# Extra TensorE products behind the last mixes of a hybrid decoder layer on eight cores

## Chip, cores and metric

One Trainium2 chip, all eight NeuronCores, one launch. Each core computes 64 of the 512 tokens; nothing is exchanged between cores. The time is device microseconds of the slowest core, as the median of the timed runs; lower is better.

## What is computed

The reference is a decoder layer with D = 1024, 512 tokens and float32 throughout: attention (native sparse plus sliding window), a projection, a residual, and then an expert network that picks 16 experts for each of 8 heads, out of 16384. The last third of the time belongs to the latter and the final norm:

```
def chunk(args):
    hc, ec, gc = args
    uc = u[ec]
    act = jax.nn.gelu(jnp.einsum('cd,ced->ce', hc, uc))
    vc = v[ec]
    return jnp.einsum('ce,ced->cd', (gc * act), vc)
...
h = h + peer_ffn(rms_norm(h, ln2_g[l]), ...)
return rms_norm(h, lnf_g)
```

## The kernel before

The kernel is written in Bass: one program for each engine, waits on semaphores by hand, and so a fixed order on each engine.

A core's 64 tokens are two waves of 32. In the expert stage the 128 partitions hold 32 tokens x 4 (a partition row is one token and one of four heads, or, for the residual and the output, one token and a quarter of its 1024 columns). There are 64 tiles (`TILES`): tiles 0 to 31 belong to wave 0, tiles 32 to 63 to wave 1. For tile n:

- POOL issues an indirect DMA (`gather`, line 939) that fetches for each partition one expert row of u and v, 2048 floats, into one of nine slots. `free_slot(n)` makes it wait until the mix that last read that slot is done. The last four tiles (`SPLIT = 4`) are fetched as halves: first four gathers of u halves, then four of v halves, each with a semaphore of its own (`u_got`, `v_got`).
- DVE (`dot`, line 1162) multiplies u with the token's activations and sums; ScalarE takes the GELU (line 833); DVE scales it with the gate (`weights`, line 1174); ScalarE spreads the weight over a diagonal (line 838, `spread_set`). ScalarE's spread of tile n waits for mix n - 4 (its buffer has four places).
- PE (`mix`, line 637) waits for `spread_set` and for the rows of v and then adds the tile to the wave's sum: four products of 128x32 by 128x256, one for each quarter of the columns, into PSUM bank 0 or 1 (`MIX_BANK`). A profile shows each product as two records, so a mix has eight.

The end of wave 1 stands behind mix 63. ScalarE squares the sum of the mixes and adds it up over a quarter (`square_f`, line 843). PE adds the four quarters of a token with one product of 128x128 by one column (`sum_f`, line 644). DVE makes the mean of it (line 1002), POOL the root (line 890), DVE the result (line 1270), and SP writes it to HBM (line 303). Wave 0 does the same during tiles 33 to 52.

At its start the kernel has 12 products of zeros, 128x128 by 128 columns (`WARM_UPS`, line 454), ahead of the first real work. PSUM bank 4 is last read long before mix 55.

Of the kernel before, what the change touches and what calls it, by code (L numbers as in the profile page):

```python
# [24 lines left out]
P = 128  # L25
# [23 lines left out]
TILES = PAIRS * TOPK  # L49
RING = 9  # L50
SPLIT = 4
WARM_UPS = 12
OUT_PARTS = 2
BATCH = 1
STEPS = 12
# [68 lines left out]
def program(nc, w, out):  # L124
# [36 lines left out]
    ident = small[:, small_at["ident"]]  # L161
# [71 lines left out]
    ps = ctx.enter_context(nc.psum_tensor("ps", [P, 8, 512], F32))  # L233
# [28 lines left out]
    H_SUM_BANK, HT_BANK, H_REP_BANKS = (3, 7), (4, 5), ((0, 4), (1, 7))  # L262
    PQ_BANK, PQT_BANK, PS_BANK = (0, 2), (4, 5), (3, 4, 6, 3)
    MIX_BANK, F_SUM_BANK = (0, 1), 2
    H_COL, F_COL = (3, 6), (9, 12)
    wave_tokens = lambda i: slice(i * WT, (i + 1) * WT)
    comp = bank(COMP_BANK)
# [30 lines left out]
    with ctx, nc.Block() as block:  # L298
# [54 lines left out]
        def _(pe):  # L353
# [49 lines left out]
            def turn(n):  # L403
                wave, kind, g, width = step_of(n)
                pe.wait_ge(S["scaled"], n + 1)
                if n >= 2:
                    pe.wait_ge(S["pT_kept"], n - 1)
                for c in range(width // P):
                    mm = pe.transpose(turned_ps(n)[:, c, :], probs[:, n % P_RING, c * P:(c + 1) * P], ident)
                mm.then_inc(S["p_turned"], 1)  # L410
# [6 lines left out]
            def weigh(s):  # L417

                wave, kind, width = pair_of(s)
                pe.wait_ge(S["pT_kept"], 2 * s + 2)  # L420
                if s == 3:
                    pe.wait_ge(S["oT_kept"], 2)
                chunks = width // P
                for c in range(chunks):
                    for g in range(2):
                        at = (g * HD, P + g * HD, 2 * P)[kind]
                        mm = pe.matmul(out_ps(wave, kind, g), vals[:, TT - chunks + c, at:at + HD], probsT[:, (2 * s + g) % 4, c, :],
                                       start=(c == 0 and kind != 1), stop=(kind == 2 and c == chunks - 1))
                mm.then_inc(S["weighed"], 1)

            def weigh_compressed(wave):

                pe.wait_ge(S["cT_kept"], 1)
                for g in range(2):
                    mm = pe.matmul(out_ps(wave, 0, g), vc[:, g, :], cprobsT[:, 2 * wave + g, :], start=False, stop=True)
                mm.then_inc(S["attended"], 1)

            def project_out(wave, b):

                if b == PAIRS:  # L440
                    pe.wait_ge(wo_in, 16)
                    pe.wait_ge(S["oT_kept"], 1 + 2 * wave)
                if b == 0:
                    pe.wait_ge(S["oT_kept"], 2 + 2 * wave)
                for c in range(4):
                    mm = pe.matmul(ps[c * WT:(c + 1) * WT, OUT_BANK, 0:QUARTER], oT[:, b, wave_tokens(wave)],
                                   wo[:, b, c * QUARTER:(c + 1) * QUARTER], start=(b == PAIRS), stop=(b == PAIRS - 1))
                if b == PAIRS - 1:
                    mm.then_inc(S["out_made"], 1)


            pe.wait_ge(S["zeroed"], 1)
            for _ in range(WARM_UPS):
                pe.matmul(ps[:, SPREAD_BANK, 0:P], zeros, zeros, start=True, stop=True)
# [24 lines left out]
            for k in range(KD):  # L479
                pe.wait_ge(q_in[k], 16)  # L480
                for g in range(2):
                    mm = pe.matmul(ps[g * OWN:(g + 1) * OWN, Q_BANK, :], x_own[:, k, :], w_q[:, k, g * HALF:(g + 1) * HALF],  # L482
                                   start=(k == 0), stop=(k == KD - 1))
# [91 lines left out]
            def turn_h(wave):  # L575
                pe.wait_ge(S["res_added"], wave + 1)
                for b in range(2):
                    mm = pe.transpose(ps[:, HT_BANK[wave], b * P:(b + 1) * P], h2[:, wave, b * P:(b + 1) * P], ident)
                mm.then_inc(S["h_turned"], 1)

            def peer_queries(wave, i):

                pe.wait_ge(wq_in[2 * i], 16)
                pe.wait_ge(wq_in[2 * i + 1], 16)
                if i == 0:
                    pe.wait_ge(S["hT_kept"], wave + 1)
                elif wave == 0:
                    pe.wait_ge(S["h_spread"], 2)
                for b in range(2):
                    for c in range(4):  # L590
                        for hh in range(4):
                            mm = pe.matmul(ps[hh * WT:(hh + 1) * WT, PQ_BANK[wave], 0:256], hT[:, b, c * WT:(c + 1) * WT],  # L592
                                           wq[2 * i + hh // 2][:, 2 * c + b, hh % 2 * 256:hh % 2 * 256 + 256],
                                           start=(b == 0 and c == 0), stop=(b == 1 and c == 3))
                mm.then_inc(S["pq_made"], 1)

            def peer_scores(wave, i):
                at = 2 * wave + i
                pe.wait_ge(S["pq_kept"], at + 1)
                for c in range(2):  # L600
                    mm = pe.transpose(ps[:, PQT_BANK[wave], c * P:(c + 1) * P], q_rows[:, c * P:(c + 1) * P], ident)
                mm.then_inc(S["pq_turned"], 1)
                pe.wait_ge(S["pqT_kept"], at + 1)
                if at == 0:
                    pe.wait_ge(S["h_mean"], 1)
                for c in range(2):
                    for hh in range(4):
                        mm = pe.matmul(ps[hh * WT:(hh + 1) * WT, PS_BANK[at], c * NK:(c + 1) * NK],
                                       q_peer[:, c, hh * WT:(hh + 1) * WT], keys[:, 4 * i + hh, c, :],
                                       start=True, stop=True)  # L610
                mm.then_inc(S["s_made"], 1)

            def sum_h(wave):
                col = H_COL[wave]
                pe.wait_ge(S["h_squared"], wave + 1)
                pe.matmul(ps[:, H_SUM_BANK[wave], 0:1], pairsum, stat[:, col:col + 1], start=True, stop=True).then_inc(S["h_summed"], 1)
# [10 lines left out]
            def start_mix(wave):  # L627
                if wave:
                    pe.wait_ge(S["h_spread"], 4)
                pe.matmul(ps[:, MIX_BANK[wave], 0:QUARTER], ident, h2[:, wave, :], start=True, stop=False)  # L630

            def mix(n):
                wave = n // (TILES // 2)
                pe.wait_ge(S["spread_set"], n + 1)
                got_v(pe, n)
                for c in range(4):
                    mm = pe.matmul(ps[c * WT:(c + 1) * WT, MIX_BANK[wave], 0:QUARTER], spread[:, n % 4, :],  # L637
                                   v_part(n)[:, c * QUARTER:(c + 1) * QUARTER], start=False, stop=(n % (TILES // 2) == TILES // 2 - 1))
                mm.then_inc(S["mixed"], 1)

            def sum_f(wave):
                col = F_COL[wave]
                pe.wait_ge(S["f_squared"], wave + 1)
                pe.matmul(ps[:, F_SUM_BANK, 0:1], pairsum, stat[:, col:col + 1], start=True, stop=True).then_inc(S["f_summed"], 1)
# [18 lines left out]
            for n in range(TILES):  # L663
                mix(n)
                if n == 0:
                    turn(10)
                    turn(11)
                if n == 1:
                    weigh(5)
                    weigh_compressed(1)  # L670
                if n == 2:
                    pe.wait_ge(S["gated"], 1)
                    project_out(1, PAIRS)
                    project_out(1, PAIRS + 1)
                    project_out(1, PAIRS + 2)
                if n == 3:
                    project_out(1, PAIRS + 3)
                    project_out(1, 0)
                    project_out(1, 1)
                if n == 4:  # L680
                    project_out(1, 2)
                    project_out(1, 3)
                if n == 5:
                    turn_h(1)
                if n == 6:
                    peer_queries(1, 0)
                if n == 7:
                    sum_h(1)
                    peer_scores(1, 0)
                if n == 9:  # L690
                    send_h(1)
                if n == 11:
                    peer_queries(1, 1)
                if n == 12:
                    peer_scores(1, 1)
                if n == 15:
                    start_mix(1)
                if n == TILES // 2 + 3:
                    sum_f(0)
            sum_f(1)  # L700

        @block.scalar
# [702 lines left out]
```

## Time and profile before

| | us |
|---|---|
| median of 3 timed runs | 318.73 |
| lowest and highest of them | 318.54, 318.95 |
| the profiled execution, its own time | 316.72 |
| its longest span, core 4 | 314.9 |
| PE busy, core 4 | 184.3 |
| DVE busy, core 4 | 179.4 |
| POOL busy, core 4 | 104.2 |
| ScalarE busy, core 4 | 104.4 |

The span runs from the first to the last instruction of a core; the execution's own time has some 2 us more around it. Lines such as L637 are lines of the kernel before. The granted clock is the share of TensorE's full clock of 2.4 GHz that a stretch had.

### The profile page before, as it was taken

How to read it: one execution, taken by the hardware profiler on the slowest of the kernel's cores; microseconds unless marked ns; L12 is line 12 of the kernel's file. 1: busy time of each engine (PE TensorE's matmuls, PEld its weight loads, DVE VectorE, ACT ScalarE, POOL GpSimd, SP SyncE). 2: the span in 40 equal slices, each digit the busy share in tenths (PEclk: the TensorE clock that was granted, in tenths of full speed). 3: DMA queues.
4: the chain of work that ended last, by engine and by line, in shares of the span. 5: the costliest groups of instructions: out<-in, count | busy, mean ns of one | idle time of the engine just before them, and what ended most of it. 6: DMA issues, size and time to landing. Idle time of an engine off the chain costs nothing.

```text
span 314.9 us, 4296 instructions; the slowest of 8 cores (310.9 to 314.9 us)
## 1 busy us (share of the span) xinstructions
PE 184.3 (59%) x1524; PEld 94.9 (30%) x1524; DVE 179.4 (57%) x524; ACT 104.4 (33%) x259; POOL 104.2 (33%) x93
## 2 busy tenths in 40 slices
PE   7799999999977673923950564056333324232250
PEld 6588897446444441411410110001000000000010
DVE  1756470076299755588379778957453534535530
ACT  3758073167322731111360331063212152211210
POOL 0101313424015135721350686075555323353000
PEclk9599999999999999585785555555555555555555
DMA  6999999999996989999999999999999999999950
GB/s 172 307 335 343 339 331 324 344 304 339 325 323 205 287 275 306 334 343 335 341 336 349 313 288 334 339 348 332 339 347 338 337 341 340 285 330 336 303 221 17
DMA packets 15285, 97.52 MB, mean 310 GB/s; under 512 B 1696, under 2 KB 2208, under 8 KB 6432
## 3 DMA queue, kind: packets, MB, share of 16 engines
q0 software_dynamic: 9792, 67.11, 64.0%
q1 hardware_dynamic: 5472, 30.14, 29.3%
q8 instruction: 12, 0.20, 0.3%
q14 instruction: 9, 0.07, 0.1%
HBM read 96.98 MB, written 0.26 MB: 309 GB/s over the span
## 4 chain that ended last, share of the span: by engine, by line
PE 34%; DMA 29%; DVE 16%; issue 11%; ACT 6%; POOL 2%; SPq 1%; POOLq 0%; DVEq 0%; ACTq 0%
DMA wo<-in_uv,expert 24%; PE ps L592 4%; DVE wo L1162 4%; DVE v_rows L1162 3%; PE ps L637 3%; DMA v_rows<-in_uv,expert 3%; PE ps L367 3%; PE ps L375 3%; PE ps L376 3%; PE ps L482 2%; DMA r<-in_xT 2%; ACT act_out L833 2%; PE ps L489 2%; PE ps L400 2%; PE ps L624 2%
## 5 line engine op out<-in xcount | busy, mean ns | idle before, releaser
L637 PE MATMUL ps<-v_rows,rstd_b 128*32 128x256 f32 x304 | 36.5, 567 | 62.9 <-ACT rstd_b L838 52.9
L939 POOL DMA_INDIRECT v_rows<-in_uv,expert x36 | 44.1, 1226 | 57.4 <-PE ps L637 44.2
L1162 DVE CUSTOM_DVE_ANT_0 v_rows<-v_rows,r 128x1024 f32<-128x1024 f32 x38 | 46.5, 1224 | 23.0 <-DMA v_rows<-in_uv,expert 22.5
L637 PE MATMUL ps<-wo,rstd_b 128*32 128x256 f32 x208 | 27.2, 614 | 50.1 <-ACT rstd_b L838 49.8
L833 ACT ACTIVATE act_out<-act_in,stat 128x1 f32<-128x1 f32 x64 | 18.9, 295 | 112.6 <-DVE act_in L1162 112.6
L939 POOL DMA_INDIRECT wo<-in_uv,expert x24 | 30.1, 1256 | 41.9 <-PE ps L637 34.8
L1162 DVE CUSTOM_DVE_ANT_0 wo<-wo,r 128x1024 f32<-128x1024 f32 x26 | 31.9, 1225 | 16.1 <-DMA wo<-in_uv,expert 15.2
L637 PEld LDWEIGHTS ps<-v_rows,rstd_b 128*32 128x32 f32 x304 | 7.7, 131 | 89.1 <-ACT rstd_b L838 84.6
L1174 DVE SCALAR_TENSOR_TENSOR wgt<-act_out,rgsum,gate 128x1 f32<-128x1 f32 x64 | 14.0, 220 | 32.1 <-ACT act_out L833 31.6
L838 ACT ACTIVATE rstd_b<-own,wgt 128x32 f32<-128x32 f32 x64 | 20.6, 321 | 20.4 <-DVE wgt L1174 19.0
L637 PEld LDWEIGHTS ps<-wo,rstd_b 128*32 128x32 f32 x208 | 5.2, 138 | 71.7 <-ACT rstd_b L838 68.2
L592 PE MATMUL ps<-r 128*32 128x256 f32 x256 | 17.5, 426 | 0.8 <-issue 0.8
L890 POOL TENSOR_TENSOR stat<-stat,half 128x1 f32<-128x1 f32 x4 | 2.5, 634 | 39.3 <-DVE stat L1002 39.3
L375 PE MATMUL ps<-x_lo,k_hi 128*128 128x512 f32 (+1 forms) x40 | 15.5, 395 | 0.0
L376 PE MATMUL ps<-x_hi,k_lo 128*128 128x512 f32 (+1 forms) x40 | 15.4, 392 | 0.0
L367 PE MATMUL ps<-x_hi,k_hi 128*128 128x512 f32 (+1 forms) x40 | 11.8, 408 | 3.5 <-ACT x_hi L743 3.5
L592 PEld LDWEIGHTS ps<-r 128*32 128x32 f32 x256 | 9.5, 123 | 8.8 <-issue 5.1
L720 ACT ACTIVATE r<-r,nmin 128x512 f32<-128x512 f32 (+1 forms) x12 | 7.7, 649 | 7.6 <-DVE nmin L1016 7.5
L385 PE MATMUL ps<-v_hi,x_hi 128*128 128x256 f32 (+2 forms) x32 | 9.9, 310 | 0.0
L386 PE MATMUL ps<-v_lo,x_hi 128*128 128x256 f32 (+2 forms) x32 | 9.5, 298 | 0.0
L387 PE MATMUL ps<-v_hi,x_lo 128*128 128x256 f32 (+2 forms) x32 | 9.5, 297 | 0.0
L367 PEld LDWEIGHTS ps<-x_hi,k_hi 128*128 128x128 f32 x40 | 7.7, 205 | 5.4 <-ACT x_hi L743 4.0
(180 smaller groups left out, 332.0 us busy)
## 6 DMA issues: line engine op xcount, KB each, us to landing
r<-in_wq SPq DMA_DIRECT2D x4, 2048.0 KB, 22.7
r<-in_w_q SPq DMA_DIRECT2D x8, 512.0 KB, 13.9
r<-in_w SPq DMA_DIRECT2D x2, 2048.0 KB, 16.8
wo<-in_w_out SPq DMA_DIRECT2D x1, 4096.0 KB, 18.8
r<-in_xT SPq DMA_DIRECT2D x8, 256.0 KB, 7.4
k_raw<-in_w_k SPq DMA_DIRECT2D x3, 512.0 KB, 9.1
r<-in_w_v SPq DMA_DIRECT2D x1, 1376.0 KB, 14.7
keys<-in_keys SPq DMA_DIRECT2D x1, 1024.0 KB, 17.8
```

Source lines behind the costliest of these rows:

```text
L367: pe.matmul(dst, k_hi[:, n % 2, k, :], x_hi[:, k, cols], start=(k == 0), stop=False)
L375: pe.matmul(dst, k_hi[:, n % 2, b, :], x_lo[:, b, cols], start=False, stop=False)
L376: mm = pe.matmul(dst, k_lo[:, n % 2, b, :], x_hi[:, b, cols], start=False, stop=(b == KD - 1))
L385: pe.matmul(dst, x_hi[:, k, ts], v_hi[:, k, 0:width], start=(k == 0), stop=False)
L386: pe.matmul(dst, x_hi[:, k, ts], v_lo[:, k, 0:width], start=False, stop=False)
L592: mm = pe.matmul(ps[hh * WT:(hh + 1) * WT, PQ_BANK[wave], 0:256], hT[:, b, c * WT:(c + 1) * WT], wq[2 * i + hh // 2][:, 2 * c + b, hh % 2 ...
L637: mm = pe.matmul(ps[c * WT:(c + 1) * WT, MIX_BANK[wave], 0:QUARTER], spread[:, n % 4, :], v_part(n)[:, c * QUARTER:(c + 1) * QUARTER], sta ...
L833: act.activation(act_out[:, n:n + 1], act_in[:, n:n + 1], ACT.Gelu_apprx_tanh, scale=stat[:, col:col + 1]).then_inc(S["geluded"], 1)
L838: act.activation(spread[:, n % 4, :], diag, ACT.Copy, scale=wgt[:, n:n + 1]).then_inc(S["spread_set"], 1)
L939: pool.indirect_dma_start(rows, None, table, bass.IndirectOffsetOnAxis(ap=at, axis=0)).then_inc(got, 16)
L1162: dve.tensor_tensor_reduce(u_part(n), u_part(n), h_reps[n // (TILES // 2)], 1.0, 0.0, ALU.mult, ALU.add, act_in[:, n:n + 1]).then_inc(S["d ...
L1174: dve.scalar_tensor_tensor(out=wgt[:, cols], in0=act_out[:, cols], scalar=rgsum[:, i:i + 1], in1=gate[:, i, s:s + BATCH], op0=ALU.mult, op ...
```

## The change

One constant names how many of the last mixes are followed by extra products, one the bank that they write. Behind each of mixes 55 to 62 PE takes three products of the identity with itself, 128x128 by 128 columns, into bank 4, and behind mix 63 two more, ahead of `sum_f(1)`. They carry no wait and raise no semaphore, and nobody reads the bank after them.

```diff
@@ -50,6 +50,7 @@
 WARM_UPS = 12
+LAST_WARM = 8
 OUT_PARTS = 2
@@ -262,6 +263,7 @@
     MIX_BANK, F_SUM_BANK = (0, 1), 2
+    IDLE_BANK = 4
     H_COL, F_COL = (3, 6), (9, 12)
@@ -697,6 +699,11 @@
                 if n == TILES // 2 + 3:
                     sum_f(0)
+                if TILES - 1 > n >= TILES - 1 - LAST_WARM:
+                    for _ in range(3):
+                        pe.matmul(ps[:, IDLE_BANK, 0:P], ident, ident, start=True, stop=True)
+            for _ in range(2):
+                pe.matmul(ps[:, IDLE_BANK, 0:P], ident, ident, start=True, stop=True)
             sum_f(1)
```

The order of PE's products at the end, before the change. `v_got0` to `v_got3` are the landings of the last four v halves, that is of mixes 60 to 63; `rows_got5` is that of mix 59.

```order
L637 MATMUL ps<-v_rows,rstd_b 32x256 [waits rows_got5,s_spread_set]
L637 MATMUL ps<-v_rows,rstd_b 32x256 x3
L637 MATMUL ps<-v_rows,rstd_b 32x256 [waits v_got0,s_spread_set]
L637 MATMUL ps<-v_rows,rstd_b 32x256 x3
L637 MATMUL ps<-v_rows,rstd_b 32x256 [waits v_got1,s_spread_set]
L637 MATMUL ps<-v_rows,rstd_b 32x256 x3
L637 MATMUL ps<-wo,rstd_b 32x256 [waits v_got2,s_spread_set]
L637 MATMUL ps<-wo,rstd_b 32x256 x3
L637 MATMUL ps<-wo,rstd_b 32x256 [waits v_got3,s_spread_set]
L637 MATMUL ps<-wo,rstd_b 32x256 x3
L644 MATMUL ps<-stat,own 128x1 [waits s_f_squared]
```

The same place with the change, from mix 60 on (L639 is `mix`, L704 and L706 are the new products, L646 is `sum_f`):

```order
L704 MATMUL ps<-small 128x128 x3
L639 MATMUL ps<-v_rows,rstd_b 32x256 [waits v_got0,s_spread_set]
L639 MATMUL ps<-v_rows,rstd_b 32x256 x3
L704 MATMUL ps<-small 128x128 x3
L639 MATMUL ps<-v_rows,rstd_b 32x256 [waits v_got1,s_spread_set]
L639 MATMUL ps<-v_rows,rstd_b 32x256 x3
L704 MATMUL ps<-small 128x128 x3
L639 MATMUL ps<-wo,rstd_b 32x256 [waits v_got2,s_spread_set]
L639 MATMUL ps<-wo,rstd_b 32x256 x3
L704 MATMUL ps<-small 128x128 x3
L639 MATMUL ps<-wo,rstd_b 32x256 [waits v_got3,s_spread_set]
L639 MATMUL ps<-wo,rstd_b 32x256 x3
L706 MATMUL ps<-small 128x128 x2
L646 MATMUL ps<-stat,own 128x1 [waits s_f_squared]
```

Three products now stand between each of these mixes and the next one's waits, and two between mix 63 and the final sum. The order on the other engines is as before.

## Rows read from the trace of the kernel before

**Rows 1.** Spans and granted clock of the cores
```profile
core 0: 314.5 us, clock 0.689
core 1: 314.4 us, clock 0.697
...
core 4: 314.9 us, clock 0.715
```

**Rows 2.** Windows of core 4: length, busy us (instructions) by engine, clock, DMA share, GB/s
```profile
core 4: us, PE busy (x) PEld busy (x) DVE busy (x) ACT busy (x) POOL busy (x), PEclk, DMA share, GB/s
180.00:300.00 120.00, 44.02 (x326) 8.56 (x322) 69.34 (x178) 32.13 (x94) 53.29 (x42) 0.50 0.99 329
```

**Rows 3.** Timeline of core 4, its last 30 us: start, length, engine, line
```profile
285.79 0.94 POOL L939 DMA_INDIRECT wo<-in_uv,tail  x1 [0.30 <-issue]
...
291.63 1.08 PE L637 MATMUL ps<-v_rows,rstd_b 128*32 128x256 f32 x8 [1.81 <-ACT rstd_b L838]
...
294.80 1.08 PE L637 MATMUL ps<-v_rows,rstd_b 128*32 128x256 f32 x8 [2.09 <-ACT rstd_b L838]
...
302.15 1.08 PE L637 MATMUL ps<-v_rows,rstd_b 128*32 128x256 f32 x8 [6.27 <-DMA v_rows<-in_uv,tail]
...
303.43 1.08 PE L637 MATMUL ps<-v_rows,rstd_b 128*32 128x256 f32 x8 [0.20 <-DMA v_rows<-in_uv,tail]
...
304.69 1.08 PE L637 MATMUL ps<-wo,rstd_b 128*32 128x256 f32 x8 [0.17 <-DMA wo<-in_uv,tail]
...
305.95 1.08 PE L637 MATMUL ps<-wo,rstd_b 128*32 128x256 f32 x8 [0.18 <-DMA wo<-in_uv,tail]
307.09 0.38 ACT L843 ACTIVATE r<-ps 128x256 f32<-128x256 f32 x1 [4.18 <-PE ps L637]
...
307.62 0.59 PE L644 MATMUL ps<-stat,own 128*128 128x1 f32 x2 [0.58 <-ACT r L843]
```

**Rows 4.** Core 4: warm-ups, then products at full level (93, 133, 153 us) and lower (146)
```profile
L454 PE MATMUL ps<-vals x24: 274/421/582, 1.0 to 6.1; 128*128 128x128 f32 x24
...
1.04 5.30 PE L454 MATMUL ps<-vals 128*128 128x128 f32 x24 [1.04 <-DVE vals L1177]
...
93.47 1.98 PE L624 MATMUL ps<-r,own 128*128 128x512 f32 x4
...
133.79 0.38 PE L616 MATMUL ps<-stat,own 128*128 128x1 f32 x2
...
146.81 1.08 PE L637 MATMUL ps<-wo,rstd_b 128*32 128x256 f32 x8 [10.45 <-ACT rstd_b L838]
147.81 3.78 PE L624 MATMUL ps<-r,own 128*128 128x512 f32 x4
...
153.08 0.64 PE ps L637 x8
```

**Rows 5.** Core 4: a mix of the chain of waits, then windows of PE with the granted clock
```profile
126.50 1.08 PE ps L637 x8
...
132.00:133.00 1.00, 1.00 (x20) 0.85 1.04 344
...
136.00:137.00 1.00, 0.35 (x8) 1.00 0.91 311
...
139.00:140.00 1.00, 0.00 (x0) 0.56 0.99 295
```

**Rows 6.** The same windows of core 2
```profile
123.00:124.00 1.00, 0.20 (x4) 0.81 0.86 262
...
127.00:128.00 1.00, 1.00 (x26) 0.99 0.97 303
```

**Rows 7.** Timelines: mix 61 of core 0, mix 60 of core 1, mix 60 of core 2
```profile
302.96 1.08 PE L637 MATMUL ps<-v_rows,rstd_b 128*32 128x256 f32 x8 [1.01 <-DMA v_rows<-in_uv,tail]
...
301.65 1.08 PE L637 MATMUL ps<-v_rows,rstd_b 128*32 128x256 f32 x8 [7.02 <-DMA v_rows<-in_uv,tail]
...
296.98 1.08 PE L637 MATMUL ps<-v_rows,rstd_b 128*32 128x256 f32 x8 [5.49 <-DMA v_rows<-in_uv,tail]
```

## The prediction

> **What bounds the kernel now.** First the cores: core 4 has the longest span (314.9 us), cores 0 and 1 are within 0.5 us of it [rows 1], so what is added must be added on all three before it can be called hidden. Then the stretches of core 4: from 180 us to 300 us the DMA engines are busy 0.99 of the time at 329 GB/s, the granted TensorE clock is 0.50 throughout (1.2 GHz, the lower of its two levels), and PE works 44 of 120 us [rows 2]. The gathered expert rows set that pace. What the change touches comes at the end of it. In order of time on core 4 [rows 3]: mixes 58 and 59 start at 291.63 and 294.80 us, released by ScalarE's spread weights after 1.8 and 2.1 us of idle PE, and the three before them are like them. Mix 60 then waits 6.27 us for the landing of its v half, and mixes 60 to 63 start at 302.15, 303.43, 304.69 and 305.95, each ended by a landing of its own: the spacing of 1.27 us is that of the landings, not of PE's work, which is 1.08 us each. Behind mix 63 (ends 307.03) nothing is covered any more: square on ScalarE, final sum on PE (0.59 us), mean on DVE, root on POOL, result on DVE, output DMA. So the time is bound by the landings up to 305.95 and by that chain after it. PE is 0.2 us from being the limit between the landings: anything on PE above that is late.
>
> **The change part by part.** It adds 8 x 3 + 2 products of 128x128 by 128 columns, all into a bank that nobody reads. No instruction moves on another engine, no wait is added.
>
> One product's price. The 12 warm-ups at the start have the same form. Their 24 records (two for each) took 5.30 us, 0.44 us for one product, with a record every 0.22 us. That is the pace of the lower level: four records of 128x512 take 3.78 us there, 0.24 for each 128 columns, and 1.98 us at the full one [rows 4]. So three cost 1.3 us at the lower level and some 0.65 us at the full one (2.4 GHz).
>
> Behind mixes 55 to 59: 1.3 us each, in gaps of some 2 us, then 6.27 us [rows 3]. Nothing waits for them: the last gather is issued at 285.79 us and waits for mix 54 at the latest by the code, and ScalarE's spread waits for mixes three tiles back. Cost 0; without that cover each would cost its full 1.3 us.
>
> Do they raise the clock for mix 60? The products behind mix 59 end near 294.80 + 1.08 + 1.3 = 297.2, and mix 60 starts at 302.15, so 4.95 us stay idle. In this trace the clock fell in less: PE's last work before one fall ended at 136.35 us, and the slice 139:140 has a mean of 0.56, so the clock fell at 139.1, 2.8 us after work ended [rows 5]. On cores 1 and 2, the two ends, the idle time ahead of mix 60 is 7.0 and 5.5 us, of which the products cover 1.3 [rows 7]. So I take the clock to be at the lower level at 302.15, whatever it did at mix 56.
>
> Behind mixes 60, 61 and 62: here the halves have landed or are about to, so the products are on the path. One mix and its three products take at most 1.08 + 1.33 = 2.41 us. At least they take 2.16, if the pipeline's tail of 0.2 us (records of 0.42 us at a spacing of 0.22) and the 32-column weight load both hide, which none of the four last mixes shows. I take 2.3, nearer the upper end, since each mix starts with a weight load issued only after its wait. All of it at the lower level: mix 63 would start at 302.15 + 3 x 2.3 = 309.05 and end at 310.13, 3.1 us late.
>
> The Trainium skill, page "TensorE: Matmul & The Clock Gate", Part 2, says that the engine pulls weight loads ahead of matmuls that are still running, so that they cost nothing. By that rule the unit is 2.16 and the sum below is +1.3 instead of +1.5. The rows at 146.81 and 147.81, where the next product starts 1.00 us after the mix did, stand between the two [rows 4].
>
> Now PE is busy without a gap from 302.15 on, and such stretches did raise the clock. On core 4 PE worked without a gap from 126.50, and the slice 132:133 has a mean of 0.85, so the clock rose at 132.3, after 5.8 us [rows 5]. On core 2 work began at 123.8 (0.20 of that slice) and the rise came at 127.0, after 3.2 us [rows 6]. These are my two ends. The span is set by the slowest of three nearly equal cores, so I take a value above the middle, 4.9 us. At the full level a mix takes 0.64 us against 1.08 and the 128-column products 1.98 against 3.78 for four records [rows 4]: 45% less for the two together. Saved: (7.98 - 4.9) x 0.45 = 1.39, where 7.98 is 310.13 - 302.15. Mix 63 then ends 3.10 - 1.39 = 1.7 us late.
>
> The two ahead of the final sum: at the full level 0.43 us, inside the 0.58 us in which PE waits for the square anyway. Cost 0, and the sum's own matmul takes some 0.38 us at the full level against 0.59 [rows 3, 4]: -0.2 us. If the clock is still low they take 0.88 us and cost 0.3.
>
> **Sum** on core 4: +1.7 - 0.2 = +1.5 us on the profiled execution's 316.72 us. That execution lies 2.0 us under the median of the timed runs, 318.73, and I add the same 1.5 us to the median: **320.2 us**. Ends: unit 2.16 and rise after 3.2 us give 2.68 - 4.36 x 0.45 - 0.2 = +0.5 us. Unit 2.41 and rise after 5.8 us give 3.43 - 2.51 x 0.45 - 0.2 = +2.1 us. The forecast's own range is 319.2 to 320.8.
>
> **The rivals.**
> (A) *The clock is at the full level when mix 60 starts, and PE keeps ahead of the landings.* This is the only way to a gain that I find. A mix and three products then take 0.64 + 0.65 = 1.29 us, the spacing of the landings, so mix 63 still starts at 305.95 but ends 0.44 us sooner, and the sum takes 0.2 us less: -0.65 us, 318.1 us. It decides at 302.15: with the clock at 1.0 there the change gains, with 0.50 it cannot. For it: with the products behind mixes 55 to 59 PE is busy some 2.4 us of each 3, so the clock may well rise there. Against it: the 4.95 us of idle time that follow on core 4, where 2.8 us were enough for a fall. Chance 8%. The Trainium skill, same page, "Why this matters for your kernels", advises to leave no idle gaps between bursts of matmuls, since the clock falls back in them; by that rule the filler would have to stand in the long gap ahead of mix 60, where there is none, and the trace agrees (the fall after 136.35).
> (B) *The clock does not rise before the end.* Then mix 63 ends 3.1 us late (3.4 at the upper unit) and the two products ahead of the sum cost 0.3 us more: +3.4 to +3.7 us, some 322.3 us. For it: the stretch is only 8 us long, and mixes with waits in between could count for less than the products without waits from which I took the rise. Against it: both gap-free stretches above rose within 6 us. Chance 6%.
> (C) *The added work vanishes between the landings.* If all three slow cores rise as early as core 2 did, and the landings of the last halves come a few tenths later than here, less than 0.6 us is left on the path: 319.0 us or less. For it: core 0 has 1.0 us of idle time ahead of mix 61 [rows 7], which would swallow most of its first three products. Against it: core 4 has only 0.2 us there [rows 3]. Chance 14%.
>
> **How the numbers follow.** A measurement of this kernel can tell 0.2%, 0.64 us, from no change. Forecast 72%, A 8%, B 6%, C 14%. The forecast lies above 0.64 us but for its lowest part, some 4 of its 72 points. A lies on the limit, half to each side. Slower: 68 + 6 + 2 of C's upper edge = 76%. Same: 4 + 4 + 12 = 20%. Faster: 4%. The range leaves out A (8%), B (6%) and a little at either end, and takes in C: 318.6 to 321.3 us.
>
> **What would show it.** In the profile after, on core 4 or whichever is slowest: (1) granted clock 0.50 in the slice in which mix 60 starts, whether or not it was 1.0 near mix 58; (2) mixes 61 and 62 start 2.2 to 2.4 us after the one ahead, released by PE's own work and no longer by a DMA; (3) a rise to 1.0 some 3 to 6 us after mix 60 starts, and a last mix of 0.64 us; (4) mix 63 ends 0.7 to 2.3 us later against its landing, the final sum takes some 0.4 us; (5) everything up to mix 60 keeps its times within the scatter of the landings. The prediction is wrong if the clock is at 1.0 when mix 60 starts, if mixes 61 to 63 are still released by landings, or if the time moves while these four mixes keep their spacing.

## The result and the profile after

The changed kernel takes 320.37 us (median of 14 runs, 319.10 to 321.45). The kernel before, run beside it, takes 318.98 us (median of 14 runs, 317.59 to 320.36). The ratio is 1.0053, with a 95% interval of 1.0035 to 1.0072: the change costs 1.1 to 2.3 us. The profiled execution took 320.56 us.

Core 2 is now the slowest. Its view of spans and clocks answers to [rows 1]:

```profile
core 0: 315.4 us, clock 0.715
core 1: 318.7 us, clock 0.718
core 2: 318.8 us, clock 0.703
```

The single spans of the cores say little: when the last rows land differs by some microseconds from core to core and from run to run. The place of the change says more. This is the timeline of TensorE on core 2 from mix 57 on, with ScalarE's square (L850); it answers to [rows 3]:

```profile
290.78 1.08 PE L639 MATMUL ps<-v_rows,rstd_b 128*32 128x256 f32 x8 [1.61 <-ACT rstd_b L845]
...
293.38 1.08 PE L639 MATMUL ps<-v_rows,rstd_b 128*32 128x256 f32 x8
...
296.45 0.64 PE L639 MATMUL ps<-v_rows,rstd_b 128*32 128x256 f32 x8 [0.51 <-ACT rstd_b L845]
297.02 0.94 PE L704 MATMUL ps<-small 128*128 128x128 f32 x6
303.52 1.08 PE L639 MATMUL ps<-v_rows,rstd_b 128*32 128x256 f32 x8 [5.57 <-DMA v_rows<-in_uv,tail]
304.53 1.65 PE L704 MATMUL ps<-small 128*128 128x128 f32 x6
306.11 1.08 PE L639 MATMUL ps<-v_rows,rstd_b 128*32 128x256 f32 x8
307.12 1.65 PE L704 MATMUL ps<-small 128*128 128x128 f32 x6
308.70 0.93 PE L639 MATMUL ps<-wo,rstd_b 128*32 128x256 f32 x8
309.56 0.94 PE L704 MATMUL ps<-small 128*128 128x128 f32 x6
310.43 0.64 PE L639 MATMUL ps<-wo,rstd_b 128*32 128x256 f32 x8
311.00 0.71 PE L706 MATMUL ps<-small 128*128 128x128 f32 x4
311.14 0.38 ACT L850 ACTIVATE r<-ps 128x256 f32<-128x256 f32 x1 [6.87 <-PE ps L639]
...
311.66 0.38 PE L646 MATMUL ps<-stat,own 128*128 128x1 f32 x2
```

Mix 60 alone still waits for a DMA. Mixes 61, 62 and 63 have no idle time ahead of them at all: the release by a landing, which each had before, is gone from the brackets. They follow 2.59, 2.59 and 1.73 us after the one ahead, where before it was 1.27. From the start of mix 60 to the start of the final sum pass 8.14 us; before it was 5.47.

The windows of the same core, TensorE's busy time and granted clock, answer to [rows 5, 6]:

```profile
295.00:296.00 1.00, 0.94 (x5) 0.65 0.98 311
...
299.00:300.00 1.00, 0.00 (x0) 0.56 0.97 266
...
303.00:304.00 1.00, 0.48 (x8) 0.50 0.99 360
...
309.00:310.00 1.00, 1.00 (x11) 0.82 0.00 0
310.00:311.00 1.00, 1.00 (x14) 1.00 0.00 0
```

The clock rose at 295.7, behind mix 58, and fell at 299.1, 1.2 us after the last product behind mix 59 had ended and over 4 us before mix 60. It rose again at 309.4, 5.8 us after mix 60 started. So core 2 had the full level for the part of the work that waits for DMA anyway and lost it ahead of the part that does not. The clock is at 0.50 when mix 60 starts on all eight cores. On six of them it had been at the full level for a while before that, and had fallen again.

One more quantity makes runs comparable, since it takes out when the rows land. The trace holds the updates of each landing's semaphore. In the kernel before, 1.80 us pass on each of the eight cores from the last update of the last v half (mix 63's) to the start of the final sum, and 9.10 us to the core's last instruction. In the changed kernel the means over the cores are 4.02 us (3.34 to 4.63) and 11.12 us. That is 2.0 us later at the end, inside the interval of the timed ratio. Below, "behind the last landing" means these two. They cannot show whether a change makes the landings themselves come sooner or later; for that there is only the timed ratio.

### The profile page after: what moved, and what is told of

Read it like the earlier page. It is cut to its first block, busy times and chain, and to the rows that moved or that the text cites. A ratio compares the mean times of both kernels' runs of the same rounds, so it can differ in the third digit from the quotient of the medians.

```text
span 318.8 us, 4400 instructions; the slowest of 8 cores (313.7 to 318.8 us)
## 1 busy us (share of the span) xinstructions
PE 200.6 (63%) x1576; PEld 107.8 (34%) x1576; DVE 180.1 (57%) x524; ACT 104.4 (33%) x259; POOL 106.9 (34%) x93
## 4 chain that ended last, share of the span: by engine, by line
PE 36%; DVE 20%; DMA 20%; issue 13%; ACT 7%; POOL 2%; SPq 1%; POOLq 0%; DVEq 0%; ACTq 0%
DMA wo<-in_uv,expert 15%; DVE v_rows L1169 5%; DVE wo L1169 4%; PE ps L594 4%; PE ps L639 4%; PE ps L369 3%; PE ps L377 3%; PE ps L378 3%; ACT act_out L840 3%; DMA v_rows<-in_uv,expert 3%; PE ps L484 2%; PE ps L626 2%; DMA r<-in_xT 2%; PE ps L402 2%; PE ps L491 2%
## 5 line engine op out<-in xcount | busy, mean ns | idle before, releaser
L639 PE MATMUL ps<-v_rows,rstd_b 128*32 128x256 f32 x304 | 37.1, 577 | 55.5 <-ACT rstd_b L845 49.9
L946 POOL DMA_INDIRECT v_rows<-in_uv,expert x36 | 45.8, 1272 | 59.4 <-PE ps L639 45.4
L639 PE MATMUL ps<-wo,rstd_b 128*32 128x256 f32 x208 | 26.6, 603 | 47.1 <-ACT rstd_b L845 45.3
L946 POOL DMA_INDIRECT wo<-in_uv,expert x24 | 31.0, 1292 | 38.6 <-PE ps L639 33.3
L639 PEld LDWEIGHTS ps<-v_rows,rstd_b 128*32 128x32 f32 x304 | 7.7, 133 | 78.9 <-ACT rstd_b L845 71.9
L639 PEld LDWEIGHTS ps<-wo,rstd_b 128*32 128x32 f32 x208 | 5.1, 136 | 66.8 <-ACT rstd_b L845 62.8
L377 PE MATMUL ps<-x_lo,k_hi 128*128 128x512 f32 (+1 forms) x40 | 16.3, 416 | 0.0
L378 PE MATMUL ps<-x_hi,k_lo 128*128 128x512 f32 (+1 forms) x40 | 16.1, 411 | 0.0
L704 PE MATMUL ps<-small 128*128 128x128 f32 x48 | 11.7, 407 | 0.0
L704 PEld LDWEIGHTS ps<-small 128*128 128x128 f32 x48 | 9.6, 292 | 5.9 <-issue 5.9
```

The lines of the kernel that those rows point to most:

```text
L377: pe.matmul(dst, k_hi[:, n % 2, b, :], x_lo[:, b, cols], start=False, stop=False)
L378: mm = pe.matmul(dst, k_lo[:, n % 2, b, :], x_hi[:, b, cols], start=False, stop=(b == KD - 1))
L704: pe.matmul(ps[:, IDLE_BANK, 0:P], ident, ident, start=True, stop=True)
L946: pool.indirect_dma_start(rows, None, table, bass.IndirectOffsetOnAxis(ap=at, axis=0)).then_inc(got, 16)
```

## Experiments

All times below are set against the kernel before on the same chip; its own median differed from chip to chip (321.07, 320.96 and 316.81 us), so only ratios are compared. The last two columns come from the profile of each run. `idle(k)` stands for k products of the identity with itself into bank 4, as in the change; the diffs are shortened to the lines that matter. In the runs' own kernels the added products have other line numbers (L650, L651 or L655).

| run | ratio (95% interval) | final sum behind the last landing, mean of 8 cores, us | end of span behind it, us |
|---|---|---|---|
| before | 1 | 1.80 | 9.10 |
| the change | 1.0053 (1.0035 to 1.0072) | 4.02 | 11.12 |
| e1_early_only | 0.9982 (0.9961 to 1.0002) | 1.80 | 9.10 |
| e2_tail_only | 1.0064 (1.0039 to 1.0090) | 3.89 | 10.99 |
| e3_tail_double | 1.0139 (1.0102 to 1.0177) | 5.60 | 12.71 |
| e8_tail_one | not timed | 2.37 | 9.46 |
| e6_sum_two | not timed | 2.06 | 9.16 |
| e7_mix_form | not timed | 2.75 | 9.84 |
| e4_bridge | 0.9993 (0.9965 to 1.0021) | 1.38 | 8.50 |
| e5_bridge_bare | 1.0010 (0.9985 to 1.0034) | 1.60 | 8.81 |
| e9_bridge_three | not timed | 1.82 | 8.91 |
| e10_bridge_mix_form | 0.9998 (0.9975 to 1.0021) | 1.36 | 8.46 |

### Which of the added products cost

The change in two halves, each as a diff against the change. Only the products behind mixes 55 to 59:

```diff
-                if TILES - 1 > n >= TILES - 1 - LAST_WARM:
+                if TILES - SPLIT > n >= TILES - 1 - LAST_WARM:
                     idle(3)
-            idle(2)
```

> Three products behind each of mixes 55 to 59, none behind 60 to 62 and none ahead of the final sum. My theory (what costs is only what stands between the landings of the last halves and their mixes): as before, within 0.2%. Mixes 60 to 63 start at their landings again, 1.27 us apart, at a granted clock of 0.50, and from the start of mix 60 to the start of the final sum pass 5.5 us on cores 0, 1 and 4 or whichever is slowest (before: 5.47 on core 4; with the change: 8.14 on its slowest core, 2). The rival (the early products cost too, by late mixes or by disturbed gathers): slower by 0.2 to 0.5%, with mix 60 later against its landing.

And only those behind 60 to 62 and ahead of the final sum:

```diff
-                if TILES - 1 > n >= TILES - 1 - LAST_WARM:
+                if TILES - 1 > n >= TILES - SPLIT:
                     idle(3)
             idle(2)
```

> Three products behind each of mixes 60 to 62 and two ahead of the final sum, none behind 55 to 59. My theory: the same loss as the whole change, ratio 1.004 to 1.007, from mix 60 to the final sum 7.4 to 8.2 us, mixes at the lower clock 2.6 us apart, a rise of the clock 4 to 6 us after mix 60 starts. The rival (the early products share in the loss, or they shorten it because the clock rises sooner after them): ratio under 1.003, or over 1.008.

The timeline of the slowest core with the early ones alone shows the landings back ahead of each of the last mixes, and mixes of the lower level:

```profile
305.49 1.08 PE L639 MATMUL ps<-v_rows,rstd_b 128*32 128x256 f32 x8 [4.57 <-DMA v_rows<-in_uv,tail]
306.94 1.08 PE L639 MATMUL ps<-v_rows,rstd_b 128*32 128x256 f32 x8 [0.37 <-DMA v_rows<-in_uv,tail]
308.24 1.08 PE L639 MATMUL ps<-wo,rstd_b 128*32 128x256 f32 x8 [0.22 <-DMA wo<-in_uv,tail]
309.51 1.08 PE L639 MATMUL ps<-wo,rstd_b 128*32 128x256 f32 x8 [0.19 <-DMA wo<-in_uv,tail]
311.18 0.59 PE L646 MATMUL ps<-stat,own 128*128 128x1 f32 x2 [0.58 <-ACT r L851]
```

Behind the last landing nothing moved, 1.80 and 9.10 us as before, and the ratio has 1 in its interval. The early products cost nothing and bring nothing that these runs resolve: the clock rose on six cores there and had fallen again by mix 60 on all. The tail alone has the whole loss (1.0064, and 10.99 us against 11.12). The rival that the early ones share in it falls.

### The price of a product, and when the clock comes back

Both runs are set against the run with the tail products alone. Six products instead of three:

```diff
                 if TILES - 1 > n >= TILES - SPLIT:
-                    idle(3)
+                    idle(6)
```

> As the run with tail products alone, but six behind each of mixes 60 to 62. It prices one product and asks where the rise of the clock stands. My theory: six take 1.58 + 3 x 0.43 = 2.9 us at the lower clock, so mix 61 starts 3.9 us after mix 60. The rise comes by the time since mix 60 started and not by the number of products: 3 to 6.3 us after it, so the rest runs at the full level, and the final sum starts some 9.5 to 11 us after mix 60: ratio 1.010 to 1.016. If the products were paid back by an earlier rise (rival), the loss would not grow: ratio near 1.005.

One product instead of three:

```diff
                 if TILES - 1 > n >= TILES - SPLIT:
-                    idle(3)
+                    idle(1)
```

> As the run with tail products alone, but one product behind each of mixes 60 to 62 instead of three. At the lower clock 0.85 + 0.43 + 0.46 = 1.74 us from mix to mix against landings 1.27 us apart: mix 63 starts 1.4 us after its landing where the clock stays low, some 1.0 us where it rises before mix 63. The two products ahead of the final sum add 0.36 us at the lower clock and nothing at the full one. So the final sum starts 2.4 to 3.6 us after the landing of the last half (1.80 before, 4.0 with the change). If a loss came only from the number of products, one third of the change's: 2.5 us. If it came from having any product there at all: 4.0 us.

On the slowest core with six, and then, from another run, on the slowest core with one:

```profile
307.00 1.08 PE L639 MATMUL ps<-v_rows,rstd_b 128*32 128x256 f32 x8 [6.30 <-DMA v_rows<-in_uv,tail]
308.01 2.93 PE L650 MATMUL ps<-small 128*128 128x128 f32 x12
310.87 0.91 PE L639 MATMUL ps<-v_rows,rstd_b 128*32 128x256 f32 x8
```

```profile
302.87 1.08 PE L639 MATMUL ps<-v_rows,rstd_b 128*32 128x256 f32 x8 [7.40 <-DMA v_rows<-in_uv,tail]
303.88 0.80 PE L650 MATMUL ps<-small 128*128 128x128 f32 x2
304.61 1.08 PE L639 MATMUL ps<-v_rows,rstd_b 128*32 128x256 f32 x8
```

Mix 61 starts 3.87 us after mix 60 with six products, 2.59 us with three, 1.74 us with one. That is 0.43 us a product and 1.31 us for the mix with everything else. The clock rose 3.4 to 4.9 us after mix 60 started with six products, 3.9 to 5.7 us with three and 3.3 to 6.7 us with one (means of 4.4, 4.7 and 4.7 us over the eight cores). The ranges overlap, so it is not shown that more products bring the clock back sooner; that they cost more is: 1.0139 against 1.0064. With one product the mixes are still 1.74 us apart where the landings are 1.27 apart, and the end stands 0.36 us later than before. The final sum stood 1.7 to 3.3 us behind the last landing by core, and on five cores below the expected range, which began at 2.4. Where the clock rises before mix 63, that mix was expected 1.0 us behind its landing; it started 0.5 to 1.2 us behind it. The mean of 2.37 us is also near the 2.5 us that a loss in proportion to the number of products would give; for one, three and six products the final sum is 0.57, 2.09 and 3.80 us later than before. What this run confirms is the spacing of 1.74 us, not the size of the loss.

### What else is in a mix and three products

A mix moves twice as many columns through as one added product, so its own streaming can be put at twice 0.43 us. Then 2 x 0.43 + 3 x 0.43 = 2.13 us of the 2.59 us is streaming; that is an estimate from the 0.43 us above. This run has the tail alone and changes the form of the products behind mixes 60 to 62; the two ahead of the final sum stay as they are:

```diff
-                    pe.matmul(ps[:, IDLE_BANK, 0:P], ident, ident, start=True, stop=True)
+                    for c in range(4):
+                        pe.matmul(ps[c * WT:(c + 1) * WT, IDLE_BANK, 0:P], ident[:, 0:WT], ident, start=True, stop=True)
```

> As the run with tail products alone, but each product of 128x128 by 128 columns is replaced by four of 128x32 by 128, one for each quarter of the partitions, the form of a mix: the same streaming time in all if the four run side by side (0.43 us at the lower clock). It asks where the 2.59 us of a mix and three products at the lower clock come from, of which 0.85 + 1.28 is streaming. If the missing 0.46 us is the change between weights of 32 and of 128 columns (their load is not hidden behind a mix): 2.1 to 2.2 us from mix 60 to mix 61. If it is any handover between products: 2.6 us still.

```profile
306.52 1.08 PE L639 MATMUL ps<-v_rows,rstd_b 128*32 128x256 f32 x8 [7.04 <-DMA v_rows<-in_uv,tail]
307.35 1.54 PE L655 MATMUL ps<-small 128*32 128x128 f32 x24
308.63 1.11 PE L639 MATMUL ps<-v_rows,rstd_b 128*32 128x256 f32 x8
309.48 1.54 PE L655 MATMUL ps<-small 128*32 128x128 f32 x24
310.76 1.11 PE L639 MATMUL ps<-wo,rstd_b 128*32 128x256 f32 x8
```

It is 2.11 and 2.13 us from mix to mix: the missing 0.46 us belongs to the passage between products with 32-column and with 128-column weights. In the changed kernel the first extra product starts 1.01 us after the mix (0.16 us more than its 0.85 us of streaming), and the next mix 1.58 us after that (0.30 us more than 1.28). In the rows of the weight loads of that kernel, core 2, the loads for the first extra product and for the next mix start only with the product that they are for (columns: start, length; PEld is the weight load):

```profile
304.53 1.35 PEld L704 LDWEIGHTS ps<-small 128*128 128x128 f32 x6 [0.81 <-issue]
...
306.11 0.20 PEld L639 LDWEIGHTS ps<-v_rows,rstd_b 128*32 128x32 f32 x8 [0.23 <-issue]
```

With products of one form, in the run above, they start 0.4 and 0.2 us ahead of it, while the work before is still running (306.92 against 307.35, 308.42 against 308.63):

```profile
306.92 0.23 PEld L655 LDWEIGHTS ps<-small 128*32 128x32 f32 x4 [0.20 <-issue]
...
308.42 0.44 PEld L639 LDWEIGHTS ps<-v_rows,rstd_b 128*32 128x32 f32 x8
```

So the Trainium skill's rule (page "TensorE: Matmul & The Clock Gate", Part 2), that weight loads are pulled ahead of running matmuls, held here between products of one form (2.11 us, the streaming alone) and not across this change of form (2.59 us). The waits for landings are the same in both runs, so they are not what holds the loads back. Whether it is the width of the weights or the place of the output that decides was not separated.

### The two products ahead of the final sum

Only the two products behind mix 63 are left of the change:

```diff
-                if TILES - 1 > n >= TILES - 1 - LAST_WARM:
-                    idle(3)
             idle(2)
```

> Only the two products ahead of the final sum. The clock is at 0.50 there, as before. My sum gave two products at the lower clock 0.88 us against 0.58 us of waiting for the square: the final sum starts 0.3 us later, 5.8 us after mix 60 instead of 5.5 on the cores whose landings are 1.27 us apart, and takes 0.59 us. With the handover seen behind the mixes of the changed kernel (0.46 us on both sides together) it would be up to 0.5 us. Rival: it starts on time, since the square is the later one.

On the seven cores whose mix 63 ran at the lower level, the final sum started 2.16 us behind the last landing instead of 1.80: 0.36 us late, near the 0.3 of my sum. On core 7 the clock rose ahead of mix 63, and there it stood at 1.36 us. In the changed kernel the clock is always up by then, and these two are hidden: core 2's sum starts at 311.66, when the square is done.

### The rival, brought about: a full clock at mix 60

The gap ahead of mix 60 is filled with products that are tied to the landings of the four last u halves (against the kernel before):

```diff
+                if TILES - SPLIT > n >= TILES - 1 - LAST_WARM:
+                    idle(4)
+                if n == TILES - SPLIT - 1:
+                    for k in range(SPLIT):
+                        pe.wait_ge(u_got[k], 16)
+                        idle((5, 5, 5, 3)[k])
+                if TILES - 1 > n >= TILES - SPLIT:
+                    idle(1)
```

> The gap ahead of mix 60 is filled: four products behind each of mixes 55 to 59, then five more at the landing of each of the first three of the last u halves and three at the fourth, and one behind each of mixes 60 to 62, none ahead of the final sum. This is the rival in which the clock is at the full level when mix 60 starts. If the clock is what the last mixes lack, it is at 1.0 there, a mix takes 0.64 us, mix 63 still starts at its landing and the final sum starts some 5.0 us after mix 60 and takes 0.38 us: 0.65 us less than before, ratio 0.998 (0.996 to 1.000). If the clock falls again in spite of the filler, the mixes take 1.08 us, one product and its handover add 0.9 us to each: slower by 0.3%. If the filler itself comes late on a core (no rise by the fourth u half), mix 60 starts up to 2 us after its landing there: slower by up to 0.6%.

The same without the last two lines:

> As the bridged run, but no product behind mixes 60 to 62. It asks whether the clock stays at the full level through four mixes of 0.64 us with 0.6 us of idle time between them. If it does: mixes of 0.64 us, final sum 5.0 us after mix 60, 0.38 us long, the same 0.6 us under before, ratio 0.996 to 1.000. If it falls in between on some cores: there the last mixes take 1.08 us and the final sum starts 5.3 to 5.5 us after mix 60, as before, and the gain is gone on them.

The same with the tail of the change, `idle(3)` in the last line and `idle(2)` ahead of the final sum:

> The gap ahead of mix 60 filled as in the bridged run, and the tail of the change itself: three products behind each of mixes 60 to 62 and two ahead of the final sum. The clock is at the full level from mix 60 on, so this is the first rival of the prediction brought about. In the changed kernel a mix and three products took 1.44 us at that level and not the 1.29 us of the prediction. So I expect mixes 1.43 us apart where the landings are 1.27 apart, mix 63 some 0.5 us after its landing, and the final sum 5.5 us after mix 60: as before, no gain left. If PE kept pace with the landings (the prediction's figure), it would be 5.0 us.

With one product behind each of the last mixes, the clock is up through the tail (core 4):

```profile
305.58 0.64 PE L639 MATMUL ps<-v_rows,rstd_b 128*32 128x256 f32 x8 [0.44 <-DMA v_rows<-in_uv,tail]
...
309.37 0.64 PE L639 MATMUL ps<-wo,rstd_b 128*32 128x256 f32 x8 [0.19 <-DMA wo<-in_uv,tail]
310.60 0.38 PE L646 MATMUL ps<-stat,own 128*128 128x1 f32 x2 [0.58 <-ACT r L857]
```

Mix 63 still starts at its landing, ends 0.44 us sooner, and the sum takes 0.2 us less. Every core ends 8.46 to 8.60 us behind its last landing instead of 9.10: the 0.65 us that the prediction gave this rival, less 0.14 us on two cores where the clock stood at 0.81.

Without those products the clock fell again in mid-tail on four of the eight cores. Core 6, windows of TensorE:

```profile
309.00:310.00 1.00, 0.43 (x8) 1.00 0.23 94
310.00:311.00 1.00, 0.36 (x8) 1.00 0.08 33
311.00:312.00 1.00, 0.63 (x8) 0.61 0.03 12
```

Mix 63 took 1.08 us there and these four cores ended 9.10 us behind the landing, as before. The other four had the gain.

With the change's own tail, three products behind each mix, the slowest core shows what the full level does not repair:

```profile
305.95 0.64 PE L639 MATMUL ps<-v_rows,rstd_b 128*32 128x256 f32 x8 [0.32 <-DMA v_rows<-in_uv,tail]
306.52 0.94 PE L650 MATMUL ps<-small 128*128 128x128 f32 x6
307.38 0.64 PE L639 MATMUL ps<-v_rows,rstd_b 128*32 128x256 f32 x8
```

The mixes are 1.43 us apart against landings 1.27 apart, the sum starts 1.82 us behind the last landing in the mean, and only the shorter sum itself is left of the gain: 8.91 us against 9.10. On core 6 of this run the filler was also late once: mix 60 started 1.35 us behind its landing, where 0.14 is usual.

The last run takes the one-product version with every filler product in the form of a mix:

> The bridged run with every filler product in the form of a mix (four of 128x32 by 128 columns), which has no handover: if that form counts for the clock as the other does, the clock is at the full level from before mix 60 to the end on all cores, mixes take 0.64 us or less, the final sum stands some 1.36 us behind the landing of the last half instead of 1.80, and each core ends 0.6 us sooner against that landing. Timed ratio 0.998, 0.996 to 1.000. If its lower density behind the last landings is not enough, the clock falls on some cores in between, as in the bridged run without products behind 60 to 62, and half of the gain is gone.

All eight cores end 8.46 us behind the last landing, 0.64 us sooner than before. Mix 62 took 0.72 to 0.94 us instead of 0.64 on all of them, for a reason that stays open, but ended before the next landing. The timed ratio is 0.9998, 0.9975 to 1.0021. It holds both the expected 0.998 and no change. So the gain is shown in the trace, behind the last landing, and not in the timed runs: 0.2% is below what they resolve, and whether the filler delays the landings a little stays open with it. I call no version a winner over the kernel before.

## Why the prediction was right, and where it was off

The forecast was the clock at the lower level at mix 60, products on the path behind it, and a rise partway: 320.2 us against 320.37 measured, +1.5 us against a ratio that means 1.1 to 2.3 us.

- *Landings bound the last mixes, with 0.2 us to spare.* Right. Shown by the brackets of the four mixes and by the run with the early products alone.
- *The products behind mixes 55 to 59 cost nothing and do not carry the clock over the gap.* Right, on all eight cores. That they could raise it for a while was left open; on six cores they did. They did hold up a mix now and then: on core 2 mix 58 started at 293.38, 2.60 us after mix 57, with no wait of its own. The 5.57 us of idle time ahead of mix 60 took that up.
- *A mix and three products take 2.3 us at the lower level, 2.16 to 2.41.* This is the term that was mis-sized. It measured 2.59 us, above the upper end and outside the 2.2 to 2.4 us of sign (2). That end was a mix and three products laid end to end, 1.08 + 1.33. The first part held: the product came 1.01 us after the mix, as the rows at 146.81 and 147.81 [rows 4] had it (1.00). The second did not: from the first product to the next mix it was 1.58 us. The prediction's reason for a value near the upper end was a weight load that waits for the landing. The run in mix form has the same waits and takes 2.11 us, so the cause is the passage between the forms, which the prediction's rows show only from mix to product.
- *The clock rises 4.9 us after mix 60 starts, 3.2 to 5.8.* Right in the middle: 4.3 to 6.2 us over the eight cores, mean 5.1. The upper end was short by 0.4 us. In the runs with the tail alone it was anything from 2.6 us (in mix form) to 6.7 us (one product), so the two stretches of [rows 5, 6] did not span what happens.
- *Mix 63 ends 1.7 us late.* It ended 1.5 to 2.8 us late, mean 2.2: start behind the landing, less the 0.14 us of before and the 0.44 us by which it is shorter. On three cores that is above the 0.7 to 2.3 us of sign (4). The difference is the unit's: the same sum with 2.59 us, a rise after 5.1 us and 45% gives 2.3 us.
- *The two ahead of the sum are hidden, and the sum is 0.2 us shorter.* Right: 0.38 us against 0.59.
- *Sum +1.5 us.* Behind the last landing it was +2.0 us. By the timed medians it was +1.4 and by the ratio +1.7 us. The interval takes in both 1.5 and 2.0, so the timed runs alone could not have shown the mis-sized term, and that the median came within 0.2 us of the forecast is in part luck.
- *Rival A.* Its core, a gain of 0.65 us if the clock is up at mix 60, was measured at 0.64 us. But the prediction gave it the change's own tail with 1.29 us for a mix and three products. They take 1.43 us, and in the bridged run with that tail 0.46 us of the gain were lost again. A full clock at mix 60 would have given this change 0.2 us in the mean and not 0.65.
- *Rivals B and C.* The clock rose on all cores (B). Core 6, whose landing of mix 61 came 2.1 us behind that of mix 60, had the smallest loss (3.34 us from landing to sum), but no core came near 1.80 (C).

## What to carry to other kernels

Filler that is to raise TensorE's clock for some work must stand in the idle stretch directly ahead of it, here the gap ahead of mix 60. Put among work that is itself paced by landings, it spends the slack first (here 0.2 us, against 1.3 us of filler) and pays at the lower clock. Before adding it, compare the spacing of what releases the work with what the work and filler take together at the lower level, the passage from one to the other included. Between the paced pieces as little as possible: with nothing there the clock fell again on four of eight cores, with one product it held on all, and three took most of the gain back. Give filler the tile form of its neighbours (0.46 us a round here). And ask first what there is to win: a full clock over the whole tail was worth 0.64 us of 319 in the trace, and no timed run resolved it.

## What the runs showed of the hardware that I had not expected

- The passage from 32-column to 128-column weights and back costs 0.46 us a round at the lower clock (2.59 us against 2.13 of streaming) and 0.34 us at the full one (1.43 us against 1.09, which mixes 62 and 63 of the run in mix form are apart on core 6, 309.51 and 310.60).
- The clock came up on core 7 of the run with only the two last products before either of them ran: it rose in the slice 310:311, with some 0.2 us of idle time between the mixes since 307.05. In the kernel before, with the same spacing on most cores, no core's did. The windows of TensorE on that core:

```profile
307.00:308.00 1.00, 0.95 (x8) 0.50 0.85 348
...
310.00:311.00 1.00, 0.82 (x12) 0.71 0.01 4
```

- Some cores got a granted clock of 0.81 instead of 1.0 in the tail: cores 2 and 3 with the bridge, cores 4 and 5 with six products and with the bare bridge. A mix took 0.74 us there against 0.64. The Trainium skill (same page, Part 1) says that once a third core of a die runs dense matmuls, the whole die is taken to 13/16 of the full clock. 0.81 is that figure, but here two of the four cores of the die had it and the other two had 1.0 at the same time.
